# The gate products of the recurrence as four 64x64 matmuls per pair of blocks

**Profiler page.** One profiled execution on the slowest core, in us unless ns is written; L12 is line 12 of the kernel. 1 busy time (PEld: TensorE's weight loads), 2 busy tenths in 40 slices (PEclk: granted clock), 3 DMA queues, 4 the chain that ended last, 5 costly groups with the idle time before them and its releaser, 6 DMA issues. The chain is left out here.

```text
span 785.8 us, 12536 instructions; the slowest of 8 cores (773.3 to 785.8 us)
## 1 busy us (share of the span) xinstructions
PE 690.5 (88%) x5067; PEld 630.6 (80%) x5067; DVE 525.8 (67%) x734; ACT 396.6 (50%) x662; POOL 327.3 (42%) x168
## 2 busy tenths in 40 slices
PE   1668699679999999999899788988979999999994
PEld 0458679569999898989797466787879999999993
DVE  0443759598898989897949698844348896870003
ACT  0243582545555555556475566653745545446420
POOL 1334205060606060601320354042637998898832
PEclk9998899889999999999999999998989999999998
DMA  7966720141424242413748713427953675665301
GB/s 210 261 186 187 236 88 21 42 152 55 161 61 154 63 152 72 144 42 121 215 162 78 217 55 108 124 92 264 305 182 116 207 211 167 200 171 168 105 2 54
DMA packets 53883, 110.21 MB, mean 140 GB/s; under 512 B 8769, under 2 KB 31041, under 8 KB 52930
## 3 DMA queue, kind: packets, MB, share of 16 engines
q1 hardware_dynamic: 44114, 97.60, 41.9%
q10 hardware_dynamic: 9072, 9.71, 3.5%
q0 software_dynamic: 640, 2.10, 0.8%
HBM read 98.88 MB, written 10.52 MB: 139 GB/s over the span
## 5 line engine op out<-in xcount | busy, mean ns | idle before, releaser
L1476 PE MATMUL c_tile<-sb_h_hi,sb_w_hi 128*128 128x260 f32 (+1 forms) x416 | 120.8, 290 | 6.4 <-DVE sb_h_lo L1711 5.2
L1476 PE MATMUL c_tile<-sb_h_lo,sb_w_hi 128*128 128x260 f32 (+1 forms) x416 | 118.7, 285 | 0.0
L306 POOL TENSOR_TENSOR a_sq<-sb_x 128x1024 f32<-128x1024 f32 (+1 forms) x16 | 33.3, 2081 | 196.0 <-DMA sb_x<-xT 168.9
L1408 POOL TENSOR_TENSOR sb_w_o_lo<-sb_raw,sb_w_hi 128x1024 fp32r<-128x1024 f32 (+1 forms) x34 | 81.3, 2415 | 27.8 <-ACT sb_w_hi L1574 27.8
L395 PE MATMUL a_proj<-a_h_hi,sb_w_hi 128*128 128x256 f32 (+1 forms) x320 | 92.0, 287 | 0.0
L395 PE MATMUL a_proj<-a_h_hi,a_w_lo 128*128 128x256 f32 (+1 forms) x320 | 90.4, 283 | 0.0
L395 PE MATMUL a_proj<-a_h_lo,sb_w_hi 128*128 128x256 f32 (+1 forms) x320 | 90.3, 282 | 0.0
L1408 POOL TENSOR_TENSOR c_w_lo<-c_raw,sb_w_hi 128x1024 fp32r<-128x1024 f32 (+1 forms) x33 | 80.2, 2451 | 17.1 <-ACT sb_w_hi L1574 17.1
L1476 PEld LDWEIGHTS c_tile<-sb_h_hi,sb_w_hi 128*128 128x128 f32 x416 | 79.8, 192 | 8.4 <-issue 5.6
L395 PE MATMUL a_proj<-sb_h_hi,sb_w_hi 128*128 128x256 f32 x256 | 76.5, 299 | 10.1 <-DVE sb_h_lo L763 5.1
L1476 PEld LDWEIGHTS c_tile<-sb_h_lo,sb_w_hi 128*128 128x128 f32 x416 | 79.7, 192 | 0.2
(11 more groups left out here) (299 smaller groups left out, 1978.3 us busy)
## 6 DMA issues: line engine op xcount, KB each, us to landing
sb_raw<-w_ada SPq DMA_DIRECT2D x40, 512.0 KB, 5.8
sb_raw<-w_in SPq DMA_DIRECT2D x20, 512.0 KB, 6.0
sb_x<-xT SPq DMA_DIRECT2D x9, 1024.0 KB, 7.9
sb_raw<-w_gate SPq DMA_DIRECT2D x12, 512.0 KB, 3.8
sb_raw<-w_up SPq DMA_DIRECT2D x12, 512.0 KB, 3.7
c_raw<-w_gate SPq DMA_DIRECT2D x10, 512.0 KB, 3.7
c_raw<-w_up SPq DMA_DIRECT2D x10, 512.0 KB, 3.8
kz<-sb_kout ACTq DMA_DIRECT2D x32, 128.0 KB, 1.9
```

The lines of the kernel that those rows point to most:

```text
L306: link(pool.tensor_tensor(sq[:, :, 0:W], xh, xh, ALU.mult))
L1408: return e.tensor_tensor(w_lo(n)[:, 0:size(n)], raw(n), w_hi(n)[:, 0:size(n)].bitcast(F32), ALU.subtract)
L1476: mm = pe.matmul(to[:, 0:W], a[:, f], b[:, k, 0:W], start=first and k == ks[0] and t == 0, stop=last and k == ks[-1] and t == 2)
```

**Starting point.**

| | before |
|---|---|
| time, median of 3 runs | 799.84 us (796.04 to 808.27) |
| span of the profiled execution, slowest core | 785.8 us (all cores 773.3 to 785.8) |
| TensorE matmul busy | 690.5 us (88%) |
| VectorE busy | 525.8 us (67%) |
| ScalarE busy | 396.6 us (50%) |
| stretch 200 to 360 us: TensorE, VectorE, ScalarE busy | 156.73, 145.75, 89.44 of 160 us |
| gate matmuls, number of instructions and median length | 128, 379 ns |
| gate reads on ScalarE, number and median length | 64, 476 and 475 ns |

**Reference program.**

```python
ub = u.reshape(b, t, N_LRU_BLOCKS, D_LRU_BLOCK)          # 8 blocks of 64
r = jax.nn.sigmoid(jnp.einsum('btni,nij->btnj', ub, lru_wa) + lru_ba).reshape(b, t, D_LRU)
i_g = jax.nn.sigmoid(jnp.einsum('btni,nij->btnj', ub, lru_wx) + lru_bx).reshape(b, t, D_LRU)
log_a = -LRU_C * r.astype(jnp.float32) * jax.nn.softplus(-lru_lambda.astype(jnp.float32))
a = jnp.exp(log_a)
bt = jnp.sqrt(-jnp.expm1(2.0 * log_a)) * (i_g * u).astype(jnp.float32)
_, hs = lax.associative_scan(comb, (a, bt), axis=1)       # h[t] = a[t] h[t-1] + bt[t]
```

**Modification.** The two 128x128 products of a tile of channels become four products of 64x64. The quarter of the array is given by the half of the partitions that holds the block's input (rows) and the half that its output goes to (columns). The first gate's two blocks use the two quarters on the diagonal and write the first PSUM bank; the second gate's two blocks use the other two quarters, so that their outputs come out in swapped halves of the second bank. ScalarE reads the second bank in two instructions of 64 partitions, each of which puts its half back in place; the bias column of the second gate is stored in swapped halves. The four products of a tile signal once, for both banks, and they wait until both banks have been read. The gate weights shrink to `[128, 8, 64]`.

```diff
--- before.py
+++ after.py
@@ -151,7 +151,7 @@
         ssum, rstd = buf("ssum", [P, W9]), buf("rstd", [P, W9])
         kout, vout = mods["kout"], buf("vout", [P, 2, NH * P])
         rows, pick = buf("rows", [P, QUAD * P]), mods["col_pick"]
-        wg, c_all = buf("wg", [P, 2 * LT, P]), buf("c_all", [P, 2, D])
+        wg, c_all = buf("wg", [P, 2 * LT, DH]), buf("c_all", [P, 2, D])
         c4 = buf("c4", [P, KT, 32])
         lv, sconv, sh = buf("lv", [P, 8, LT]), buf("sconv", [P, LT, 3]), buf("sh", [P, LT])
         sbias, hlast, cnew = buf("sbias", [P, LT]), buf("hlast", [P, LT]), buf("cnew", [P, LT, 4])
@@ -353,12 +353,15 @@
                 W = width(g)
                 if i0 == 0:
                     pe.wait_ge(conved, g + 1)
-                for i in (i0, i0 + 1):
-                    n = 2 * LT * g + i
-                    if n >= 2:
-                        pe.wait_ge(gate_read, n - 1)
-                    pe.matmul(gps[n % 2][:, 0:W], wg[:, LT * (i % 2) + i // 2, :], u[:, i // 2, 0:W],
-                              start=True, stop=True).then_inc(gate_mm, 1)
+                j = i0 // 2
+                n = 2 * LT * g + i0
+                if n >= 2:
+                    pe.wait_ge(gate_read, n)
+                for a, b in ((0, 0), (1, 1), (0, 1), (1, 0)):
+                    rows, cols = slice(DH * a, DH * a + DH), slice(DH * b, DH * b + DH)
+                    t = int(a != b)
+                    mm = pe.matmul(gps[t][cols, 0:W], wg[rows, LT * t + j, :], u[rows, j, 0:W], start=True, stop=True)
+                mm.then_inc(gate_mm, 2)
 
             def tile(n, part=None, to=None):
 
@@ -528,8 +531,15 @@
                     act.wait_ge(gate_mm, n + 1)
                     if i == 0 and g:
                         act.wait_ge(scanned, g)
-                    act.activation((tr, ti)[i % 2][:, i // 2, 0:W], gps[n % 2][:, 0:W], ACT.Tanh, scale=0.5,
-                                   bias=lv[:, 5 + i % 2, i // 2:i // 2 + 1]).then_inc(gate_read, 1)
+                    if i % 2 == 0:
+                        act.activation(tr[:, i // 2, 0:W], gps[0][:, 0:W], ACT.Tanh, scale=0.5,
+                                       bias=lv[:, 5, i // 2:i // 2 + 1]).then_inc(gate_read, 1)
+                        continue
+                    for half in range(2):
+                        here, there = slice(DH * half, DH * half + DH), slice(DH - DH * half, P - DH * half)
+                        ins = act.activation(ti[there, i // 2, 0:W], gps[1][here, 0:W], ACT.Tanh, scale=0.5,
+                                             bias=lv[here, 6, i // 2:i // 2 + 1])
+                    ins.then_inc(gate_read, 1)
 
             def half_log_a(g):
 
@@ -1767,13 +1777,10 @@
     values = w_in[:, 8 * P:12 * P].reshape(KT // 2, 2, P, NH * P).transpose(0, 2, 1, 3).reshape(KT // 2, P, PIECE)
     pieces = [tile(w_in, m) for m in (12, 13, 14, 15, 4, 5, 6, 7)] + list(values)
     pieces += [tile(w_in, m) for m in (16, 17, 18, 19, 0, 1, 2, 3)]
-    gates = np.zeros((P, 2, LT, P), np.float32)
-    for n, name in enumerate(("lru_wa", "lru_wx")):
-        for b in range(2 * LT):
-            r = slice(DH * (b % 2), DH * (b % 2 + 1))
-            gates[r, n, b // 2, r] = f(i[name])[0, b]
+    gates = np.stack([f(i[n])[0].reshape(LT, P, DH).transpose(1, 0, 2) for n in ("lru_wa", "lru_wx")], 1)
     lru = [cols(f(i["conv_w"])[0, t]) for t in range(4)] + [cols(f(i["conv_b"])[0])]
     lru += [cols(f(i[n])[0].reshape(-1)) for n in ("lru_ba", "lru_bx", "lru_lambda")]
+    lru[-2] = np.roll(lru[-2], DH, 0)
     down = np.zeros((KT, ND, P, PIECE), np.float32)
     for m in range(KT):
         for n, (k0, k1) in enumerate(DOWN):
@@ -1793,7 +1800,7 @@
         "lams": c(np.stack([f(i[n])[0] for n in ("lam_q1", "lam_k1", "lam_q2", "lam_k2")])),
         "w_in": c(np.stack(pieces)),
         "lru_cols": c(np.stack(lru, 1)),
-        "w_gates": c(gates.reshape(P, 2 * LT, P)),
+        "w_gates": c(gates.reshape(P, 2 * LT, DH)),
         "ident": np.eye(P, dtype=np.float32),
         "sample_bias": sample_bias,
         "w_o": c(np.stack([tile(w_out, m) for m in range(KT)])),
```

**Predicted.** TensorE was taken to bound the projection, VectorE close behind. Per group, 1.3 us saved less 0.48 us for the extra read nets about 0.8 us; over seven groups 6 us, about half off, 3 us: 797 us, range 790 to 805.

**Effect.** The kernel now needs 0.81% more time.

| | time, us, median of 22 runs each |
|---|---|
| before | 801.98 (789.70 to 841.29) |
| after | 804.96 (794.10 to 845.21) |
| ratio after to before | 1.0081, 95% interval 1.0047 to 1.0116 |

The change made the kernel slower by 0.8%, some 6.5 us. The ratio compares fast runs alone, leaving out those in which the cores of one die ran at a lower clock, as cores 6 and 7 did in the profiled execution of after (0.919 and 0.911, against 0.951 for core 0); the medians of all 22 runs lie 3.0 us apart.

A forecast was written before the change was run, and what follows sets the result against it.

The forecast's parts named there:

- the sum: Over the projection: net about 0.8 us less in each of seven groups, 6 us, about half taken off, 3 us.
- TensorE bounds the projection, and the groups form a loop through ScalarE and VectorE: Projection of eight groups: TensorE bounds, VectorE close behind; gate products wait for convolution, recurrence for ScalarE, ScalarE for gate products.
- The four quarters overlap, so a pair costs TensorE 0.43 us and not 0.86: Gate products on TensorE: eight quarter instructions overlap, a pair takes 0.43 us instead of 0.86, 14 us less TensorE work.
- give back 1.3 us to a group: First three pairs of each group on TensorE: 3 x 0.43 = 1.3 us saved.
- The extra read puts 0.48 us ahead of the exponentials: Fourth pair of a group on ScalarE: second gate read twice at 0.48 us, so 0.48 us comes back.
- Both banks must be read before the next pair starts: Between pairs on TensorE: both gate banks must now be read first; no size of its own, one reason for halving.
- take half off the gain: Whole projection: about half off 6 us, as the convolution already holds TensorE 0.86 us and both banks must be read.
- Seven groups alike: Loop of the projection: the same net saving of about 0.8 us in each of seven groups, 6 us.
- The ways in which it would be slower: Gate products: quarters overlapping not at all, 830 us, or only two at a time, 803 us; slower by over 2%: 0.05.
- the quarters do not overlap: Gate products: eight instructions take 1.7 us a pair, 27 us more, plus 3 us of ScalarE reads, 830 us.
- only two at a time: Gate products: two quarters overlapping gain TensorE nothing, and ScalarE's reads make it 803 us.

**Why the prediction was wrong.**

The prediction was 797 us, 3 us less than the 799.84 us measured before it. The change made the kernel 6.5 us slower instead (a ratio of 1.0081). That the median, 804.96 us, still lies inside the range of 790 to 805 us is luck: the direction was wrong, and the loss came by steps that the sum did not have.

A few words for what follows: a pair is the gate products of one tile of 128 channels, and each of the eight groups of positions has four. In every group the convolution is followed by the four pairs on TensorE, their tanh reads on ScalarE, the exponentials there, and the recurrence on VectorE, which must end before the next convolution.

**The main cause** is the second gate's extra read on ScalarE, on which the joint wait of a pair makes TensorE wait. A read of 64 partitions takes 470 ns and one of 128 takes 475 ns, so splitting it costs a whole read, and with the halves crossed over the reads of a pair take 1.45 us where they took 0.84. That lies in the loop twice: on the way to the second pair, which waited 0.97 us for it, and ahead of the exponentials. With the second bank read in one instruction (its halves left swapped), and all else of the change kept, the kernel took 1.0015 (0.9979 to 1.0052) of the time before, against 1.0081 (1.0047 to 1.0116); with two reads, not crossed, put alone into the kernel before it took 1.0056 (1.0017 to 1.0094).

Step by step:

- *TensorE bounds the projection, and the groups form a loop through ScalarE and VectorE.* The loop is right. In a full-clock group the time from the end of the convolution to the recurrence grew from 16.70 to 18.05 us, and from one convolution to the next from 38.66 to 39.39 us on core 0, while TensorE, the supposed bound, was busy for 4.2 us less of 160.
- *The four quarters overlap, so a pair costs TensorE 0.43 us and not 0.86.* The overlap is right: a second set of quarter products added just 0.43 us. The price is wrong, and this is the first failed step. A pair costs 0.79 us, as each pair pays 0.36 us for going over to 64x64 tiles and back, with no weight load hidden across the switch; the prediction had no term for it. Against 0.86 us the gain is 0.07 us a pair, and 0.07 x 32 = 2 us in all, not 14 us. Of the three pairs that were to give back 1.3 us to a group, the two between the second and the last gave 0.12 us (7.25 to 7.13 us); the first one's gain is lost in the wait of the second pair.
- *The extra read puts 0.48 us ahead of the exponentials.* Right in kind, too small: the way from the last pair to the recurrence grew by 0.64 us (5.66 to 6.30), and with one read it was 5.69 us. The read costs 0.61 us, as two whole reads overlap (the second starts 0.37 us after the first) and the half reads do not.
- *Both banks must be read before the next pair starts*, which the prediction only named as one of the reasons to take half off the gain. That is the second failed step, and it has the larger loss: 0.83 us in a full-clock group (3.79 to 4.62 us from the convolution to the second pair). ScalarE begins the first pair's reads late, behind a rounding, two evacuations and a table load of 1.28 us, so they are the last to end; before, the second pair's first product needed only the first of them. With one read but the joint wait, 0.23 us of it is left.
- *Seven groups alike.* They are not: from the first group's convolution to the second's the time grew by 2.6 us (42.15 to 44.77, medians over the cores), half of the 5.1 us that the first six steps from one convolution to the next lost. There ScalarE's norm and rounding, 4.05 and 1.92 us, stand ahead of the third pair's reads, and the last pair's wait for them grew from 1.36 to 3.50 us. With one read the first group took 42.62 us.
- *The sum.* Expected 0.8 us less in a group, measured -0.12 + 0.64 + 0.83 = 1.35 us more up to the recurrence in a full-clock group, of which VectorE's shorter chain gives back 0.62 us on core 0. That the chain would absorb a part was no term of the prediction either. On this core the gate products took 5.9 us longer from first to last (303.3 to 309.2 us), against a measured loss of 6.5 us.
- *The ways in which it would be slower*: the prediction had it that the quarters do not overlap (30 us more), or only two at a time (3 us more, the reads' price). Neither happened, as all four overlap. With 128x128 products, reads not crossed and all else of the change the kernel took 1.0105 (1.0039 to 1.0171), so the quarters were, by the rows, the part that helped: 0.32 us a group or more.

What stays open: the changed kernel was not run with a wait and a signal of its own for each bank, nor with two reads that are not crossed. So the joint wait's share of the loss, and the crossing's, are read from rows and not from times.

**What to carry to other kernels.**

Price a reader of PSUM by instructions, not by partitions: a layout that makes TensorE faster but has the result read in one more piece moves the cost to the engine that the loop may be waiting for. Take the price from start to start of neighbouring reads, as whole reads overlapped by 0.1 us here and half reads did not. When two products get one wait and one signal, look at which of their readers ends last in the busiest place of the loop, and in the first group as well as in a steady one; here, with the 128x128 products, the joint wait and signal alone cost 1.0043 (1.0007 to 1.0079). Small products in quarters pay for leaving and re-entering the full array each time, so batch them between two switches; four quarter products took 0.43 us and the switches 0.36 us.

**What the hardware showed.**

- Four 64x64 float32 products of 256 columns, one in each quarter, took 0.43 us together, as a set issued a second time shows; two of them at a time write different halves of one PSUM bank from different halves of the rows. The Trainium skill, "TensorEngine Tiling (Array Packing)", section Gotcha 1: PSUM Pressure, states that different row tiles cannot access the same bank simultaneously. If the two products of a bank took turns, a set would take at least 0.86 us, an estimate from 0.43 us for one product. The trace does not show it: the four start within 0.02 us of each other, and the measurement decides here, for products that write different partitions of the bank.
- The switch to 64x64 tiles and back took 0.36 us a pair, with weight loads idle for 0.35 us ahead of the gates and 0.39 us behind them.
- Two tanh reads of 128 partitions by 256 started 0.37 us apart. Half reads of 64 partitions started 0.47 to 0.48 us apart, and a half read that writes the other half of the partitions started 0.50 us after the whole read ahead of it, against 0.37 us for one that does not. Why was not tested.
- VectorE's second product of the recurrence took 2.21 us before and 1.55 us where it started 1.0 us later against GpSimd's sums, and a delay of 1.35 us ahead of the recurrence cost the loop of that core only 0.73 us. That GpSimd is the cause was not tested.
